# A four-layer decoder trunk on eight cores: when the first weight tiles are loaded, and where three value projections stand in TensorE's order

### Which function is being tuned?

```python
for layer in range(DEPTH):                      # D_MODEL 1024, SEQ 2048
    h = rms_norm(x, norm_mix_g[layer])
    proj = h @ a_w_in[idx]                      # q, f_raw, inp (the values), gate, xq
    # HGRN2, per head: f = sigmoid(f_raw), k = 1 - f, v = inp
    #   S_t = diag(f_t) S_{t-1} + k_t v_t^T,  o_t = S_t^T q_t
    # mix = rms_norm(o) * silu(gate)
    x = x + concatenate([mix, xa]) @ w_out      # xa: cross-attention into 256 memory tokens
    h2 = rms_norm(x, norm_mlp_g[layer])
    x = x + square(relu(h2 @ w_up)) @ w_down
```

### What does the change do?

GpSimd issues two weight tiles instead of one after the first piece of x has landed, and no longer issues the other four right behind the squares of the first group. The three that are left of the five follow at the head of step 2 of layer 0, behind GpSimd's squares of the last group of tokens. TensorE computes the value projections of units 0, 1 and 2 at the end of their own steps 0, 1 and 2, and the query projection of unit 0 in step 0. From unit 3 on the values, and from unit 1 on the queries, stay where they were. The two functions hold the code that stood in the step.

```diff
+    def hg_v_pe(pe, l, k):
+        h, g = divmod(k, 4)
+        wq = wtile(W["qv", l][h])
+        pe.wait_ge(*landed(W["qv", l][h]))
+        pe.wait_ge(*hold(BV_, "hvtk", (l, k)))
+        for c in range(4):
+            ins = acc(pe, ps[:, BV_, c * 128:(c + 1) * 128],
+                      [(hT[:, kc, g * GS + c * 128:g * GS + (c + 1) * 128], wq[:, kc, 128:256]) for kc in range(8)])
+        ins.then_inc(*up("pe_hV", (l, k)))
+
+    def hg_q_pe(pe, l, k):
+        h, g = divmod(k, 4)
+        pe.wait_ge(*hold(BQ_, "hqe", (l, k)))
+        proj(pe, BQ_, wtile(W["qv", l][h]), 0, g).then_inc(*up("pe_hQ", (l, k)))
+        if g == 3:
+            wl.done(W["qv", l][h], "pe_hQ", (l, k))
...
     def hg_pe(pe, l):
+        early = 3 if l == 0 else 0
...
-            if 0 <= i - 1 < NU:
-                k = i - 1
...
-                ins.then_inc(*up("pe_hV", (l, k)))
+            if early <= i - 1 < NU:
+                hg_v_pe(pe, l, i - 1)
             if 0 <= i - 2 < NU:
...
-            if 0 <= i - 1 < NU:
-                pe.wait_ge(*hold(BQ_, "hqe", (l, i - 1)))
-                proj(pe, BQ_, wq, 0, (i - 1) % 4).then_inc(*up("pe_hQ", (l, i - 1)))
-                if (i - 1) % 4 == 3:
-                    wl.done(W["qv", l][(i - 1) // 4], "pe_hQ", (l, i - 1))
+            if min(early, 1) <= i - 1 < NU:
+                hg_q_pe(pe, l, i - 1)
             elif i > NU:
                 opm_pe(pe, l, next(fill), BQ_)
+            if i < early:
+                hg_v_pe(pe, l, i)
+                if i == 0:
+                    hg_q_pe(pe, l, 0)
...
     def hg_pool(pool, l):
...
-            if i < NU:
+            if (2 if l == 0 else 0) <= i < NU:
                 load_until(pool, "pe_hFG", (l, i))
...
         @block.gpsimd
...
             pool.wait_ge(*at("x0", 0))
-            load(pool, 1)
+            load(pool, 2)
             nm_sq_pool(pool, 0, 0, 0)
-            load(pool, NSLOT - 1)
```

### What did one profiled run look like?

How to read it: one execution, slowest core, us unless ns; L and a number is a source line. 1 busy time by engine, 2 the same in 40 slices (tenths; PEclk the granted TensorE clock), 3 DMA queues, 4 the chain that set the end, 5 groups by cost and what they waited for, 6 DMA issues and landing times.

```text
span 3436.9 us, 54682 instructions; the slowest of 8 cores (3428.9 to 3436.9 us)
## 1 busy us (share of the span) xinstructions
PE 3297.6 (96%) x18866; PEld 1608.3 (47%) x18866; DVE 1554.7 (45%) x2427; ACT 1773.9 (52%) x2757; POOL 830.8 (24%) x996
## 2 busy tenths in 40 slices
PE   6899999999999999999999979999999999999999
PEld 2566444444454444444445434444456564444444
DVE  5678453123567553222165564221178874621122
ACT  4678454432667455322557665224458884534422
POOL 3688221000232112000220001000058881200000
PEclk9999999999999999999999999999999999999999
DMA  6232123323251113333264603432332221233323
GB/s 149 36 45 32 25 31 56 37 37 44 32 62 14 19 25 52 41 37 37 31 95 108 127 1 45 54 38 37 43 50 36 28 32 25 31 42 38 38 37 111
DMA packets 260921, 160.04 MB, mean 47 GB/s; under 512 B 6832, under 2 KB 249776, under 8 KB 260656
## 3 DMA queue, kind: packets, MB, share of 16 engines
q0 software_dynamic: 226928, 116.24, 27.4%
q1 hardware_dynamic: 33728, 40.31, 3.7%
HBM read 255.98 MB, written 16.78 MB: 79 GB/s over the span
## 4 chain that ended last, share of the span: by engine, by line
PE 88%; DVE 6%; issue 3%; ACT 2%; DMA 1%; POOL 0%; DVEq 0%; ACTq 0%; SPq 0%; POOLq 0%
PE ps L437 84%; PE ps L543 1%; DVE scr L1331 1%; PE ps L1562 1%; DVE hT L563 1%; PE ps L1569 1%; DVE scr L1355 1%; DMA wslot<-win 0%; DVE scr L1338 0%; DVE mixT L1350 0%; DVE scr L2048 0%; PE ps L1148 0%; DMA wslot<-wup 0%; PE ps L447 0%; DMA xT<-x 0%
## 5 line engine op out<-in xcount | busy, mean ns | idle before, releaser
L437 PE MATMUL ps<-hT,wslot 128*128 128x512 bf16 x6880 | 1536.6, 380 | 11.4 <-DVE scr L1355 6.4
L437 PE MATMUL ps<-mixT,wslot 128*128 128x512 bf16 (+1 forms) x4576 | 1063.8, 381 | 35.1 <-ACT mixT L2032 11.5
L437 PEld LDWEIGHTS ps<-hT,wslot 128*128 128x128 bf16 x6880 | 665.4, 98 | 798.6 <-issue 23.8
L927 DVE TENSOR_TENSOR xT<-ps,xT 128x512 f32<-128x512 f32 x512 | 353.9, 691 | 1218.6 <-PE ps L437 1216.7
L908 ACT ACTIVATE scr<-ps 128x512 f32<-128x512 f32 x512 | 304.7, 595 | 869.9 <-PE ps L437 868.2
L437 PEld LDWEIGHTS ps<-mixT,wslot 128*128 128x128 bf16 x4576 | 448.0, 98 | 581.5 <-issue 58.1
L437 PE MATMUL ps<-scr,wslot 128*128 128x512 bf16 (+1 forms) x1120 | 274.1, 370 | 0.0
L910 ACT ACTIVATE mixT<-scr 128x512 bf16<-128x512 f32 x384 | 242.0, 630 | 35.9 <-ACT scr L908 1.1
L424 POOL DMA_DIRECT2D wslot<-wdn x64 | 56.2, 878 | 788.6 <-PE ps L437 788.6
L424 POOL DMA_DIRECT2D wslot<-wup x64 | 56.5, 883 | 693.4 <-PE ps L437 693.4
L437 PEld LDWEIGHTS ps<-scr,wslot 128*128 128x128 bf16 x1120 | 109.3, 98 | 122.5
(11 more groups left out here) (168 smaller groups left out, 3340.5 us busy)
## 6 DMA issues: line engine op xcount, KB each, us to landing
wslot<-wup POOLq DMA_DIRECT2D x64, 512.0 KB, 6.2
wslot<-wdn POOLq DMA_DIRECT2D x64, 512.0 KB, 5.7
wslot<-win POOLq DMA_DIRECT2D x53, 512.0 KB, 6.1
wslot<-wout POOLq DMA_DIRECT2D x23, 512.0 KB, 5.8
xT<-x SPq DMA_DIRECT2D x8, 1024.0 KB, 20.3
wslot<-wkv POOLq DMA_DIRECT2D x16, 512.0 KB, 7.0
y<-xT SPq DMA_DIRECT2D x6, 1024.0 KB, 4.2
ud<-scr SPq DMA_DIRECT2D x8, 512.0 KB, 6.7
```

The costliest lines, as they stand in the source:

```text
L437: ins = pe.e.matmul(out, a, b, start=i == 0, stop=i == len(pairs) - 1)
L927: dve.e.tensor_tensor(xT[:, o, gs(g)], ps[:, mlp_bank["dn", l, hp, o, g], :], xT[:, o, gs(g)], ALU.add).then_inc(*up("dnadd", (l, hp, o, g)))
```

### How long did it take before?

| what | value |
|---|---|
| time, median of 3 | 3437.58 us (3435.65 to 3438.8) |
| profiled execution: time / span | 3438.4 us / 3436.9 us |
| spans of the 8 cores | 3428.9 to 3436.9 us |
| granted TensorE clock, mean of each core | 0.990 to 0.992 |
| TensorE busy | 3297.6 us, 96% |
| ScalarE / VectorE / GpSimd busy | 52% / 45% / 24% |
| chain of waits that ended last: TensorE's share | 88% |

### What happened to the run time?

Change in run time: +0.16%.

The changed kernel takes 3443.22 us in the median, beside 3437.76 us for the kernel before, measured in the same rounds. The ratio is 1.0016, with a 95% interval of 1.0008 to 1.0023: slower, by 3 to 8 us. In some executions of every kernel the cores of one or both dies ran at a lower granted clock and took longer; medians of times count them, ratios and core spans leave them out.

What follows compares the result with a forecast made beforehand. TensorE, with 96% of the span, was taken to bound the kernel. About 1 us late less 1.95 us gone from step 3 made about 1 us won: 3436.5 us, 8 times in 10 between 3431.5 and 3440.

Steps and rivals of the forecast that it cites:

- The first weight tile lands as before, the second near 39.7 us: At the kernel's start: first weight tile lands unchanged at 29.29 us, second near 39.7 us if about 1,000 packets, served in order.
- Three late tiles cost nothing: Weight loads: the three tiles issued later have some 30 us before their use and should cost nothing.
- Values and queries of unit 0 take 1.95 and 1.9 us behind the second tile: Step 0: both wait for the second weight tile, end near 43.5 us; forget of unit 1 ends about 0.7 us later.
- Values of unit 1 wait for the copy and end near 55.7 us: Step 1: they wait for ScalarE's copy of unit 0's values, ending near 55.7 us; forget of unit 2 about 0.4 us later.
- Step 2 loses the 1.95 us of the values of unit 1: Step 2: 1.95 us of value projection leaves, but KV then waits for the copy of the transpose, no size given.
- Values of unit 2 end at 71.5 us and forget of unit 3 is 1 us late: Step 2: the values wait for the second copy, done at 69.55 us, and end at 71.5 us; forget of unit 3 follows late.
- Step 3 gives 1.95 us back: Step 3: it lacks 1.95 us of value projection, set against forget of unit 3 being about 1 us late.
- The rival that was named: Step 0: second tile lands some microseconds later, delaying forget of unit 1 and all behind it, 3441 us; no separate chance given.

### Why was the prediction wrong?

The main cause: three value projections and one query projection were taken from places where they covered a wait of TensorE for ScalarE or VectorE, and put into places where they themselves had to wait, 3.04, 5.09 and 4.84 us. TensorE's clock fell to half in the two long waits, and right behind the short one, so that the 32 matmuls of each of the three value projections took 2.90, 3.57 and 3.57 us instead of 1.95 us. With the new order alone the kernel took 1.0018 times as long (1.0008 to 1.0029), the whole of the change's 1.0016; with the new loads alone 1.0002 (0.9992 to 1.0011).

About 1 us was to be won, 3436.5 us; measured were 3443.22 us. The steps in turn, by moments of core 4, the slowest core in both traces. A unit is one head with one group of 512 tokens, and a copy is ScalarE's, which frees the PSUM bank that the next values need.

- The first weight tile lands as before, the second near 39.7 us. It held: 28.41 us (29.29 before) and 39.04 us. In the trace of before the two DMA queues moved as many packets each between 21 and 30 us, though one moved 1.99 and the other, the weight queue, 0.51 MB:

```profile
q1 hardware_dynamic: 1006, 1.99, 72.9%
q0 software_dynamic: 1010, 0.51, 43.2%
```

The Trainium skill, "DMA: Bandwidth & Descriptors", section "Queues, rings and completion order", says that a DMA engine takes turns between its queues packet by packet; the traces agree. Fewer tiles behind the first in its own queue did not bring it sooner: with the new loads alone the first forget matmul began at 29.2 us in the median of the 8 cores, and at 28.0 us before.

- Three late tiles cost nothing. It held: with the loads alone the stretch from TensorE's first forget matmul to the scores of unit 3 was 64.3 us, the same as before.
- Values and queries of unit 0 take 1.95 and 1.9 us behind the second tile, and forget of unit 1 ends 0.7 us late. This was put too low. Behind the wait of 3.04 us they took 2.90 and 2.64 us. Forget of unit 1 was 1.3 us late (its last matmuls ended at 44.20 + 1.89 = 46.1 us, against 42.17 + 2.57 = 44.7 us before), though the first tile had come 0.9 us earlier; counted from the first forget matmul it was 2.5 us late in the median of the 8 cores. Most of this came back by luck: the sum of squares behind it, 3.62 us at half clock before, took 1.89 us, which the forecast did not have.
- Values of unit 1 wait for the copy and end near 55.7 us; forget of unit 2 is 0.4 us late. This is the step that failed. The wait was there, until 54.64 us, about 0.9 us later than forecast (55.7 - 1.95 = 53.75 us); but the values then took 3.57 us and forget of unit 2 took 3.03 us, and ended at 61.0 us instead of 57.1 us: 3.9 us late. The durations of busy stretches, 1.95 and 1.89 us, had been used for work behind 5 us of idleness. The granted clock of the values was 0.50.
- Step 2 loses the 1.95 us of the values of unit 1, and KV, the state update, then waits for the copy of the transpose. The forecast named this wait and gave it no size. It took 1.30 us, and from the scores to KV only 0.3 us came back (1.91 us instead of 2.24 us, medians of the 8 cores).
- Values of unit 2 end at 71.5 us and forget of unit 3 is 1 us late. This failed with the step above. It started from a copy that was taken to stand still at 69.55 us. That copy waits for VectorE, which waits for KV, which had become late with forget of unit 2: it ended at 73.05 us. The values took 3.57 us again, and forget of unit 3 ended at 78.9 us instead of 72.4 us, 6.5 us late.
- Step 3 gives 1.95 us back, since the values are gone from it. The size came near, 1.8 us, but for another reason. From the scores to the queries the changed kernel took 2.39 us (81.08 to 83.47 us) and the kernel before 2.47 us: without the values KV waited 1.19 us for the copy of the transpose, and their absence won 0.1 us. The rest came from the clock, which here favoured the changed kernel: its gate projection took 1.89 us, and 3.22 us before. The timeline of before:

```profile
73.04 3.22 PE L437 MATMUL ps<-hT,wslot 128*128 128x512 bf16 x8
...
76.31 0.40 PE L437 MATMUL ps<-scr 128*128 128x64 bf16 x8
...
76.77 1.95 PE L437 MATMUL ps<-wslot,hT 128*128 128x128 bf16 x32
78.55 0.39 PE L437 MATMUL ps<-scr 128*128 128x128 bf16 x4
78.78 3.62 PE L437 MATMUL ps<-hT,wslot 128*128 128x512 bf16 x16
```

The next queries began at 83.47 instead of 78.78 us: 4.7 us lost on this core where 1 us was to be won, and 5.7 us in the median of the 8 cores, counted from the first forget matmul.

With 22 idle matmuls in each of the two waits the values of units 1 and 2 took 1.95 us and the forget projections behind them 1.89 us, and the stretch fell from 69.9 to 65.9 us; in the cores' spans about 2 of the 5.7 us came back. The Trainium skill, "TensorE: Matmul & The Clock Gate", section "What's actually happening", says that half clock is the state of rest and that activity releases it; the traces agree, with 0.50 granted behind the wait and 1.00 where it was filled.

The clock behind those two waits is not all. With unit 0 alone moved, which waits for no copy, the cores' spans were 2.6 us over before. In the old place the values and queries of unit 0 kept TensorE at work while the norm of the third group was made; without them the last sum of squares ran at half clock (3.57 us instead of 1.89 us, medians of the 8 cores), and the forget projection ahead of it ended 0.8 us late, most likely from the wait in step 0; no run separates the two. With a bank of its own for the values of unit 1 the two 5 us waits were gone, and 1.7 us of the stretch and 2.8 us of the spans still stayed: the last sum of squares ran at low clock there too (3.14 us), and KV waited 1.40 us for the copy of the transpose, which the values used to cover. Filling the waits took 3.9 us out of the stretch but only about 2 us out of the spans. The trace shows 1.4 us of this difference behind the stretch, where values behind a wait of 2.83 us lost clock on 7 of 8 cores; whether they did so in the eight executions without a trace stays open.

The rival that was named, a second tile that lands late and gives 3441 us, did not happen: the tile came when forecast. The time on that side came from another mechanism, which the trace of before already showed. Its first forget matmuls took 3.57 us behind 10.96 us of idleness; the granted clock of that stretch reads 1.00, so that there only the length shows it. Its second sum of squares, behind a thinly filled stretch, ran like this (timeline, start and us; then the windows view, where the granted clock stands behind the busy times of the engines, 0.76 and then 0.50):

```profile
44.54 3.62 PE L543 MATMUL ps<-mixT,cstb 128*128 128x512 bf16 x8
```

```profile
38.66:44.36 5.70, 3.46 (x8) 0.80 (x8) 5.70 (x10) 5.11 (x9) 0.00 (x0) 0.76 1.11 237
44.54:47.95 3.41, 3.41 (x9) 1.21 (x8) 0.61 (x1) 0.01 (x1) 2.59 (x5) 0.50 1.18 233
```

### What carries over to other kernels?

In an engine that works its list in order, work that could be done earlier may be the cover for a wait where it stands: before moving it, write down for the old place what will be waited for once it is gone, and for the new place which buffer it must find free (here a PSUM bank, until ScalarE's copy). Price work behind a wait (here of 3 to 5 us) by rows that stand behind such a wait in the same trace, not by rows of a busy stretch, and move every later wait along with whatever feeds it. To tell such effects from the scatter of the slowest core, which is as large, compare one marked stretch on all cores.

### What did the runs show of the hardware?

- The cost of idleness on TensorE outlives it: behind a wait of 5.09 us, 32 small matmuls took 3.57 instead of 1.95 us, and the 8 large ones behind them 3.03 instead of 1.89 us. Two waits of 5 us cost about 4.8 us in lower clock ((3.57 - 1.95) x 2 + 1.14 + 0.40 us). Behind a wait of 3.04 us the values took 2.90 us and the queries 2.64 us, 1.7 us more than at the full clock.
- A stretch need not be idle for the clock to fall. In the kernel before, TensorE was busy 3.46 of 5.70 us between 38.66 and 44.36 us, and the 8 matmuls behind it ran at 0.50.
- Matmuls that do nothing for the result and fit into the wait (21 or 22 in 4.91 us) keep the granted clock at 1.00.
- The same wait can cost its clock or not. Behind a wait of 2.83 us, at the same place of the list, 32 small matmuls took 1.95 us on all 8 cores in both traces of the changed kernel, and 2.72 to 3.58 us on 7 of 8 cores of the kernel with filled waits.
